# First layer's memory keys and values as half groups behind pairs of attention units

### Which function is being tuned?

```python
h = h + even_mixer(rmsnorm(h, mix_g), *mix_params, t5_bias, layer)   # layer 0
...
h = h + memory_xattn(rmsnorm(h, mg), rmsnorm(mem, sg), wq, wkv, qg, kg, wo)

def memory_xattn(h, m, wq, wkv, qg, kg, wo):
    q = rmsnorm((h @ wq).reshape(bsz, seq, M_HEADS, M_DIM), qg)      # 4 heads of 128
    k, v = jnp.split(m @ wkv, 2, axis=-1)
    k = rmsnorm(k.reshape(bsz, -1, M_HEADS, M_DIM), kg)
    logits = jnp.einsum('bshd,bmhd->bhsm', q, k).astype(jnp.float32) * M_DIM ** -0.5
    p = jax.nn.softmax(logits, axis=-1).astype(v.dtype)
    o = jnp.einsum('bhsm,bmhd->bshd', p, v).reshape(bsz, seq, M_HEADS * M_DIM)
    return o @ wo
```

### Which lines change?

`wkv0` moves in the weight stream from behind `wq0` to in front of `even_out`. Its products are taken as four groups (two column halves by two row blocks), each in two parts of four tiles, behind the twos of units of the even attention, which becomes `Paired`; the idle matmuls there go. `mem` is loaded in the even projection, and its norm taken there. The keys are normalised and turned in `even_out`; the queries are turned unscaled, and their factor is applied in the softmax. In the even projection ScalarE evicts both row blocks, and the lambda of the mixer is computed with job 7 instead of 6.

```diff
-            plan += [("even_tail", KT, S), ("even", 7 * KT, HALF), ("even_out", 2 * KT, HALF)]
+            plan += [("even_tail", KT, S), ("even", 7 * KT, HALF), ("wkv0", 2 * KT, HALF), ("even_out", 2 * KT, HALF),
+                     ("wq0", KT, HALF), ("wo0", 8, HALF)]
...
# Project.scalar
+            if self.memory:
+                self.memory.scalar(act, s, n)
             c.wait_output(act, m, i0 + len(kts) - 1, s, self.others[n])
-            act.activation(dst[0], c.bank[2 * (n % 2)][:, 0:width], ACT.Copy,
-                           scale=c.inv[:, 2:3] if self.scale else 1.0).then_inc(s["drained_by_act"], 1)
+            for b in range(1 if self.shared else NB):
+                act.activation(dst[b], c.bank[2 * (n % 2) + b][:, 0:width], ACT.Copy,
+                               scale=c.inv[:, 2 + b:3 + b] if self.scale else 1.0).then_inc(s["drained_by_act"], 1)
...
         self.turn.copy_high(act, s, len(self.jobs) - 1)
+        if not self.turn.scale:
+            self.turn.root(act, s, len(self.jobs) - 1)
...
# Residual.tensor, TurnedResidual
+            self.behind_quarter(pe, s, n)
...
+        self.core.split_high(act, self.m.first + 1)
+        self.turn.square_rows(act, s, 2)
+        self.turn.copy_high(act, s, 2)
         super().scalar(act, s)
...
+        self.core.split_low(dve, self.m.first + 1)
+        self.turn.scale_rows(dve, s, 2, step)
+        self.turn.copy_low(dve, s, 2)
         super().vector(dve, s)
+
+    def behind_quarter(self, pe, s, n):
+        if n == 0:
+            self.turn.turn_rows(pe, s, 2)
...
# Attention: a unit may carry a factor for each row
+                if u.row is not None:
+                    scale = u.row[:, j:j + 1]
...
# Fill: a group in parts
+        step = KT // parts
+        all_parts = [(g, range(n * step, (n + 1) * step)) for g in range(len(groups)) for n in range(parts)]
+        self.parts = dict(zip(places or range(len(all_parts)), all_parts))
...
# Paired.tensor
         score(0)
         score(2)
+        if source:
+            source.tensor(pe, s)
         self.groups.tensor(pe, s, 0)
+        if source:
+            source.arrive(pe, s, KT - 1)
...
# Select
-    LAMBDA = 6
+    LAMBDA = 7
...
+class MemoryRows:
+    JOB = 6
+    def load(self, pool, s):
+        pool.wait_ge(s["tiles_turned"], self.after)
+        pool.dma_start(self.rows, self.dram).then_inc(self.core.mem_loaded, 16)
+        pool.wait_ge(self.core.mem_loaded, 16)
...
# memory_stages
+    if layer == 0:
+        out = [Project(c, x, ask, source=rows, scale=True, batches=[plain], scale_rows=False)]
+    else:
+        out = [Project(c, x, ask, source=rows, scale=True),
+               Project(c, x, [(wkv, n * KT, range(KT), HALF, [u[:, b, n * HALF:(n + 1) * HALF] for b in range(NB)])
+                              for n in range(2)], source=Source(c, mem, x, gain=f"l{layer}_src", norm=True), scale=True,
+                       batches=[both, None])]
...
# even_mixer
-    st.append(Attention(c, units, fill=16))
+    groups = [(c.plan["wkv0"], n * KT, b, u[:, b, n * HALF:(n + 1) * HALF], memory.inverse[:, b:b + 1])
+              for n in range(2) for b in range(NB)]
+    source = Source(c, memory.rows, x, gain="l0_src", base=3)
+    st.append(Paired(c, units, Fill(c, groups, x, parts=2, places=(0, 1, 2, 3, 4, 5, 6, 8), source=source)))
```

More of the change, by code:

```diff
@@ L197, in stream_plan @@
         if layer == 0:
-            plan += [("even_tail", KT, S), ("even", 7 * KT, HALF), ("even_out", 2 * KT, HALF)]
-        else:
-            plan += [("odd", 6 * KT, HALF), ("odd_out", 2 * KT, HALF)]
-        plan += [(f"wq{layer}", KT, HALF), (f"wkv{layer}", 2 * KT, HALF), (f"wo{layer}", 8, HALF)]
+            plan += [("even_tail", KT, S), ("even", 7 * KT, HALF), ("wkv0", 2 * KT, HALF), ("even_out", 2 * KT, HALF),
+                     ("wq0", KT, HALF), ("wo0", 8, HALF)]
+        else:
+            plan += [("odd", 6 * KT, HALF), ("odd_out", 2 * KT, HALF), ("wq1", KT, HALF), ("wkv1", 2 * KT, HALF),
+                     ("wo1", 8, HALF)]
         plan += [(f"up2_{layer}", FT * KT // 2, HALF), (f"down2_{layer}", 2 * FT, HALF)]
@@ L314 @@
          "branch_filled", "heads_joined", "products_ready", "branch_added",
-         "keys_scored", "keys_positive", "keys_summed", "lam_sums", "lam_exps"]
+         "keys_scored", "keys_positive", "keys_summed", "lam_sums", "lam_exps",
+         "mem_squares", "mem_means", "mem_roots"]
 class Steps:
@@ L390, in __init__ @@
         sem = nc.alloc_semaphore
+        self.mem_loaded = sem("mem_loaded")
         self.slot_loaded = [sem(f"slot_loaded{i}") for i in range(RING)]
@@ L564, with __init__ @@
 class Turn(Stage):
-    def __init__(self, core, batches, base=0, ring=4):
+    def __init__(self, core, batches, base=0, ring=4, shared=True, scale=True):
         super().__init__(core)
-        self.base, self.ring, self.batches = base, ring, []
+        self.base, self.ring, self.batches, self.scale = base, ring, [], scale
         cols = seg = group = 0
@@ L589, in __init__ @@
         assert cols <= 80
-        self.by = [("act", "dve") if kind == "pair" else (("act",) if g % 2 == 0 else ("dve",))
+        self.by = [("act", "dve") if kind == "pair" else (("dve",) if shared and g % 2 else ("act",))
                    for _, groups, _ in self.batches for g, _, _, _, kind, _, _ in groups]
@@ L622, in square_rows, with root @@
             act.activation(sq, src, ACT.Square).then_inc(s["squares_ready"], 1)
-        if segments:
-            act.wait_ge(s["means_ready"], self.roots[n])
-            act.activation(c.stat[:, cols], c.stat[:, cols], ACT.Sqrt).then_inc(s["roots_ready"], 1)
+        if segments and self.scale:
+            self.root(act, s, n)
+    def root(self, act, s, n):
+        c, cols = self.core, self.batches[n][2]
+        act.wait_ge(s["means_ready"], self.roots[n])
+        act.activation(c.stat[:, cols], c.stat[:, cols], ACT.Sqrt).then_inc(s["roots_ready"], 1)
     def copy_high(self, act, s, n):
@@ L655, in scale_rows @@
                 m.then_inc(s["means_ready"], 1)
[L656 to L659, removed]
+        if segments and self.scale:
+            self.invert(dve, s, n, step)
+        for i, src, factor, at in segments if self.scale else ():
             h, w = src.shape[1], src.shape[2]
@@ L665, in scale_rows, with invert @@
             m.then_inc(s["rows_scaled"], 1)
+    def invert(self, dve, s, n, step):
+        cols = self.batches[n][2]
+        dve.wait_ge(s["roots_ready"], self.roots[n])
+        step(dve.reciprocal(self.core.stat[:, cols], self.core.stat[:, cols]))
     def copy_low(self, dve, s, n):
@@ L709, in __init__ @@
         self.core, self.rows, self.dst, self.tiles, self.norm = core, rows, dst, tiles, norm
-        self.banks = {0: (0, 1, 2, 3), 4: (4, 5, 6, 7), 2: (4, 5, 6, 7, 2, 3)}[base]
+        self.banks = {0: (0, 1, 2, 3), 4: (4, 5, 6, 7), 2: (4, 5, 6, 7, 2, 3), 3: (2, 3, 4)}[base]
         self.early = 0
@@ L910, in __init__ @@
     def __init__(self, core, x, jobs, loads=None, source=None, scale=False, batches=None,
-                 masked=0, select=None):
+                 masked=0, select=None, memory=None, scale_rows=True):
         super().__init__(core)
+        self.memory = memory
         self.select = select
@@ L916, in __init__ @@
         self.x, self.jobs, self.loads = x, jobs, loads
-        self.turn = Turn(core, batches or [None] * len(jobs), base=4, ring=2 if select else 4)
+        self.shared = not select
+        self.turn = Turn(core, batches or [None] * len(jobs), base=4, ring=2 if select else 4, shared=self.shared,
+                         scale=scale_rows)
         ends = [j[0].ends_slot(j[1] + len(j[2]) - 1) for j in jobs]
@@ L923, in gpsimd @@
             pool.memset(self.core.bias[0:DH, 0:self.masked, S - DH:S], NEG)
+        if self.memory:
+            self.memory.load(pool, s)
         if self.loads:
@@ L928, in rows_there @@
     def rows_there(self, engine, s, n):
-        engine.wait_ge(s["drained_by_act"], n + 1)
-        engine.wait_ge(s["drained_by_dve"], n + 1)
+        if self.shared:
+            engine.wait_ge(s["drained_by_act"], n + 1)
+            engine.wait_ge(s["drained_by_dve"], n + 1)
+        else:
+            engine.wait_ge(s["drained_by_act"], NB * (n + 1))
     def tensor(self, pe, s):
@@ L991, in vector @@
                 self.select.vector(dve, s, step, n)
[L992 to L998, removed]
+            if self.memory:
+                self.memory.vector(dve, s, n)
+            if self.shared:
+                c.wait_output(dve, m, i0 + len(kts) - 1, s, self.others[n])
+                ps = c.bank[2 * (n % 2) + 1][:, 0:width]
+                if self.scale:
+                    i = dve.tensor_scalar(dst[1], ps, c.inv[:, 3:4], None, ALU.mult)
+                else:
+                    i = dve.tensor_copy(dst[1], ps)
+                i.then_inc(s["drained_by_dve"], 1)
             if self.turn.batches[n][0]:
@@ L1004, in vector @@
```

(128 more changed lines are left out.)

### Where does the old version spend its time?

One profiled execution on the slowest core, in us unless ns is written; L12 is line 12 of the kernel. 1 busy time (PEld: TensorE's weight loads), 2 busy tenths in 40 slices (PEclk: granted clock), 3 DMA queues, 4 the chain that ended last, 5 costly groups with the idle time before them and its releaser, 6 DMA issues.

```text
span 1703.2 us, 20946 instructions
## 1 busy us (share of the span) xinstructions
PE 1632.2 (96%) x8484; PEld 1380.6 (81%) x8484; DVE 1035.3 (61%) x1405; ACT 856.8 (50%) x1179; POOL 23.6 (1%) x26
## 2 busy tenths in 40 slices
PE   7988988999999999999899999999999999999999
PEld 7876876899987888877677888888888877778887
DVE  5554748688846554579766555455554765765553
ACT  4364655666635444444555544354443554664442
POOL 0000002000000000000000000000000000000000
PEclk9988988999999999999999999999999999999999
DMA  7746324455554555544042655555454432525553
GB/s 266 289 149 209 144 99 149 161 186 185 180 191 173 174 195 179 187 155 168 8 172 99 235 185 186 186 181 188 179 192 178 193 124 82 191 107 190 178 193 124
DMA packets 42961, 289.96 MB, mean 170 GB/s; under 512 B 5049, under 2 KB 5199, under 8 KB 9969
## 3 DMA queue, kind: packets, MB, share of 16 engines
q1 hardware_dynamic: 38272, 271.93, 44.0%
q0 software_dynamic: 4592, 16.69, 2.8%
HBM read 287.51 MB, written 8.55 MB: 174 GB/s over the span
## 4 chain that ended last, share of the span: by engine, by line
PE 86%; DVE 8%; ACT 2%; DMA 2%; issue 1%; DVEq 1%; SPq 0%; POOL 0%; ACTq 0%
PE bank L459 25%; PE bank L461 25%; PE bank L460 25%; PE bank L465 6%; DVE low L427 2%; DMA raw<-stream_dram 2%; PE bank L729 2%; PE bank L1338 1%; ACT high L416 1%; PE bank L1649 1%; DVEq L2568 1%; DVE stat L647 1%; DVE u L995 0%; PE bank L611 0%; PE bank L1845 0%
## 5 line engine op out<-in xcount | busy, mean ns | idle before, releaser
L427 DVE TENSOR_TENSOR low<-raw,high 128x2048 fp32r<-128x2048 f32 x255 | 583.0, 2295 | 376.3 <-ACT high L416 375.2
L416 ACT ACTIVATE high<-raw 128x2048 fp32r<-128x2048 f32 x257 | 488.8, 1913 | 373.3 <-DMA raw<-stream_dram 364.4
L459 PE MATMUL bank<-high,xh 128*128 128x512 f32 (+1 forms) x1232 | 486.2, 395 | 6.3 <-DVEq L2568 2.9
L461 PE MATMUL bank<-high,xl 128*128 128x512 f32 (+1 forms) x1232 | 478.2, 388 | 0.0
L460 PE MATMUL bank<-low,xh 128*128 128x512 f32 (+1 forms) x1232 | 477.4, 388 | 0.0
L459 PEld LDWEIGHTS bank<-high,xh 128*128 128x128 f32 x1232 | 232.5, 189 | 54.4 <-issue 4.2
L461 PEld LDWEIGHTS bank<-high,xl 128*128 128x128 f32 x1232 | 232.2, 188 | 48.3
L460 PEld LDWEIGHTS bank<-low,xh 128*128 128x128 f32 x1232 | 232.7, 189 | 44.7
L459 PE MATMUL bank<-high,hh 128*128 128x512 f32 x440 | 171.9, 391 | 0.0
L461 PE MATMUL bank<-high,hl 128*128 128x512 f32 x440 | 171.3, 389 | 0.0
L460 PE MATMUL bank<-low,hh 128*128 128x512 f32 x440 | 171.2, 389 | 0.0
(11 more groups left out here) (234 smaller groups left out, 1546.4 us busy)
## 6 DMA issues: line engine op xcount, KB each, us to landing
raw<-stream_dram SPq DMA_DIRECT2D x257, 1024.0 KB, 4.8
band_wide_dram<-band_rows_dram POOLq DMA_DIRECT2D x1, 3072.0 KB, 28.3
t_wide_dram<-t_rows_dram POOLq DMA_DIRECT2D x1, 2304.0 KB, 14.7
u<-mem_dram POOLq DMA_DIRECT2D x2, 1024.0 KB, 5.3
bias<-band_wide_dram POOLq DMA_DIRECT2D x1, 2048.0 KB, 15.0
rel_wide_dram<-rel_rows_dram POOLq DMA_DIRECT2D x1, 1920.0 KB, 15.6
bias<-t_wide_dram POOLq DMA_DIRECT2D x1, 1536.0 KB, 9.1
bias<-rel_wide_dram POOLq DMA_DIRECT2D x1, 1280.0 KB, 7.0
```

Source lines behind the costliest of these rows:

```text
L416: act.activation(self.high[:, n % RING, :], self.raw[:, n % RING, :], ACT.Copy).then_inc(self.high_split, 1)
L427: dve.tensor_tensor(self.low[:, n % RING, :], self.raw[:, n % RING, :], self.high[:, n % RING, :].bitcast(F32), ALU.subtract).then_inc(sel ...
L459: pe.matmul(out, lh, rh, start=start, stop=False)
L461: return pe.matmul(out, ll, rh, start=False, stop=stop)
```

### How fast was the old version?

| what | us |
|---|---|
| median of three runs | 1703.13 |
| the profiled execution, its own time | 1705.0 |
| the profiled execution, its span | 1703.2 |
| TensorE (PE) busy | 1632.2 (96%) |
| VectorE (DVE) busy | 1035.3 (61%) |
| ScalarE (ACT) busy | 856.8 (50%) |
| granted TensorE clock, mean | 0.984 |
| VectorE `low` split of one slot, mean of 255 | 2.295 |
| ScalarE `high` split of one slot, mean of 257 | 1.913 |

### What was expected?

The even attention was taken to wait mostly for VectorE's softmax, with open TensorE time for the fill. Attention +17.3, removed projection -27.4, evictions -1.4, output +2.3, query +3.5 gave -5.7 us: 1697.5 us, range 1691 to 1704.

### Did it help?

The kernel now needs 0.74% more time.

The changed kernel took 1715.16 us (median of four runs, 1714.11 to 1717.79) beside 1701.88 us for the kernel before, a ratio of 1.0074 with a 95% interval of 1.006 to 1.0089: slower by about 12.6 us. The profiled executions differ by 10.7 us in their spans (1703.2 before, 1713.9 after).

The account below looks back on a forecast made before the run.

Parts of the forecast that it names:

- the length of the new attention: Even attention: 47.4 us of TensorE work plus slow start, first softmax and tail make 55 us, 17.3 more.
- Some 14 of the 37.7 us are open: Even attention before the change: an estimated 23 us of TensorE work leaves some 14 us for the fill.
- VectorE doesn't bind: Even attention: with four more splits and eight tile evictions VectorE has near 43 us of work, below the stage's length.
- The strongest way to the other side: Even attention: low clock without idle matmuls, fills twice as long, waits on ScalarE splits; 64 us, total 1706.5; slower: chance 0.12.
- the output stage: Stage after the even attention: eight turns for the keys and a later slot split cost 2.3 us.
- the stage that goes: Key and value projection, from 889.55 to 916.96 us: removed as a stage, saving 27.4 us.
- the query stage: Query projection: now ends in its own norm, with no next matmuls to hide it, about 3.5 us more.
- The 1.4 us from VectorE's evictions: Projection before the even attention: its VectorE tail loses two evictions of 0.76 us, saving 1.4 us.

### Why was the prediction wrong?

The main cause: the new even attention took 68.0 us where 55 were forecast, since TensorE waited and ran at its lower clock there, and splits of weight slots into their high and low parts stood in ScalarE's and VectorE's order ahead of the softmax. With idle matmuls holding the clock in that stage and the four splits in it left out it took 57.2 us, and the kernel as long as the kernel before (1.0007 of it, 0.9997 to 1.0016). The order in twos is enough to bring such a loss about: taking the even attention's units two at a time, without any fill, slowed the kernel before by 0.80% (13.6 us), as much as the whole change did (0.74%, 12.6 us). What the moved projection saved elsewhere, it cost inside the attention. Of the 13.6 us, 8.7 were TensorE's lower clock: with idle matmuls in its waits near the stage's end the twos cost 0.29% (4.9 us).

- **The step that failed** was the length of the new attention: 47.4 us of TensorE's work and 7.6 us for a slow start, the first softmax and a tail, "I expect 55 us". It took 68.0 us, and 37.7 before. The work was near: with the clock held and the splits left out TensorE was busy for 54.7 us in the stage, 6.7 of them with idle matmuls, so some 48. What came on top was some 20 us and not 7.6, and 10.8 of that went with the low clock and the splits (68.0 to 57.2). In twos alone the stage took 48.3 us before anything was filled in, with a tail of 13.2 us behind the last row maximum, against 4.6. The old order turned and multiplied one unit while the next one's softmax ran; in twos the last two units come late and together, TensorE waits 3.3 and 2.9 us for the last two twos, its clock falls to 0.50, and the last turns and products take nearly double.
- **"Some 14 of the 37.7 us are open"** is not what the trace of the kernel before shows. There TensorE was busy, as modelled, for 35.3 of the 37.7 us (3.1 of it idle matmuls), and its waits inside the stage add up to 2.4 us:

```profile
PE bank L465 <- DVE o L1958: 1.7, 2, 0.9
PE bank L611 <- DVEq L2568: 0.7, 1, 0.7
```

The open time came with the order in twos: TensorE was busy for 34.4 of 48.3 us, as the scores kept it busy for 8.0 us instead of 14.6 and the stage became longer. The fill and the memory rows' turns are 24.3 us of work. They made the stage 19.7 us longer than in twos alone, so some 4.6 us went into gaps; with idle matmuls against the low clock in both, and the splits left out, 13.0 us longer (57.2 against 44.2), so some 11. The middle of the stage grew by 10 us (29.4 in twos alone, 39.5 in the changed kernel): first TensorE had no gap left (busy 5.00 of 5 us in each window from 825 to 845 us), then VectorE's masked softmax was the limit (4.7 to 4.8 of 5 us from 850 to 865).

- **"VectorE doesn't bind"** held for the sum of its work (43.0 us busy in the stage, near 43 forecast) and not for its order. With the four slot splits left out on ScalarE and VectorE the changed kernel was 0.52% (8.9 us) faster: the middle lost 3.6 us, where VectorE had waited up to 2.1 us for a split's high part and then split for 2.29 us, with the next softmax behind it.
- **The strongest way to the other side was named, and it came.** It was the low clock at the start, with fills at half speed and the splits in ScalarE's order, forecast at 1706.5 us. With the clock held by idle matmuls, the changed kernel took 0.52% (8.9 us) less; with the splits left out as well 0.67% (11.4 us) less, which is the time of the kernel before. The low clock was priced for the start alone: it came a second time at the end of the stage, after a wait of 3.4 us, again in the output stage (0.74 in the window from 880 us), and after the query projection (0.68 from 925 us), where the memory attention took 12.0 instead of 10.5 us, and 11.0 with the clock held. That last term was missing from the sum.
- **The smaller terms**: the stage that goes did save 27.4 us; the output stage cost 2.9 more (2.3 forecast, though part of it was the clock and not the turns: in twos alone it cost 3.0 more with no keys to turn); the query stage 3.2 more (3.5 forecast). The 1.4 us from VectorE's evictions can't be seen in the attention's start, 811.67 us, 0.3 later than before: with the splits left out it began at 809.89 and with the last fill part moved one place earlier at 812.12 us, and neither edit touches what lies ahead of it. VectorE was idle for 4.0 us from 795.7 us, as ScalarE first had two evictions, two copies and a slot's high part to do, and the search that ends the stage began at about the same time as before.

Of the clock, the Trainium skill's page "TensorE: Matmul & The Clock Gate", Part 1, says that the slow state is the default and activity releases it, and that there are two levels. The trace agrees: the records show 0.50 and 1.00 in whole windows, the fall came after waits, and idle matmuls in the waits kept it at 1.00.

What stays open: why the order in twos still costs 4.9 us with the clock held was read from the stretches (start 0.7, middle 1.3, tail 4.6 longer than before) and not taken apart by a run of its own; these add up to some 6.5 us in one execution, and the intervals of the runs leave 3.1 to 6.8. `Paired` also has one bank for the outputs of two units and waits until both are taken, where `Attention` has two; with the clock held TensorE waited 0.3 us for that. The low clock at the output stage's start was removed in no run of the changed kernel; in twos alone that stage took 30.5 us with it and 27.5 without. Moving the last fill part one place earlier gave 1.0051 with an interval that overlaps the changed kernel's, so whether that helps is not settled. A fill behind single units was not tried.

### What carries over to other kernels?

Before filling an engine's gaps, read them from its waits and its busy time in that stage, and not from the stage's length less an estimate of the work: here the estimate gave 14 us and the trace 2.4. Then run the new order of work without the fill: if the order alone costs time, no sum of moved work will show it. Open time in a stage is worth something only where the fill can stand, and the end of a chain (the last unit's softmax, turn, product and scaling) has to be priced by itself, at the clock that the waits there leave. Work that another stage needs later, such as a weight split, is not free on an engine that has time to spare when it stands in that engine's order ahead of the next step of the chain.

### What was not expected of the hardware?

Idle matmuls, whose results nothing uses, made the kernel faster: 72 of them (28, 28, 8 and 8) behind the last four steps of the attention in twos took the ratio from 1.0080 to 1.0029, and the output stage behind it from 30.5 to 27.5 us. In the kernel before TensorE's waits near that stage's end were 0.7 and 0.9 us, and the granted clock stayed at 1.00; in twos they were 3.3 and 2.9 us, and it fell to 0.50 from 845 us on. In the changed kernel with the idle matmuls the clock held through the whole attention and still fell to 0.68 at the start of the output stage, where TensorE waited twice for 1.5 us.
